# Token-major gates and branch projections, and two section sums moved into a norm wait

**Trace summary.** The page is one execution under the profiler, slowest core; times in us unless marked ns, Lnnn a source line. Parts: engine busy times, 40 slices in busy tenths (PEclk is TensorE's granted clock), DMA queues, the critical chain, the costliest instruction groups (busy, mean ns, idle before and its releaser), DMA issues. The chain is left out here.

```text
span 1530.5 us, 26227 instructions
## 1 busy us (share of the span) xinstructions
PE 1516.4 (99%) x9471; PEld 1369.6 (89%) x9471; DVE 1297.7 (85%) x1492; ACT 958.7 (63%) x1103; POOL 29.2 (2%) x45
## 2 busy tenths in 40 slices
PE   8999999999999999999999999999999999999997
PEld 7999999999999999999988888888888888888886
DVE  7997788687774798778599999999999999999998
ACT  3535445444443534544398788888878788788785
POOL 0000000000000000000010000000000000000100
PEclk9999999999999999999999999999999999999999
DMA  9947589388996645778389999999999999999993
GB/s 348 334 147 221 165 281 312 109 277 286 365 387 241 207 138 156 241 268 294 101 301 396 410 394 401 385 366 412 368 382 382 373 410 361 391 375 379 411 393 142
DMA packets 228897, 471.01 MB, mean 308 GB/s; under 512 B 16156, under 2 KB 130004, under 8 KB 228820
## 3 DMA queue, kind: packets, MB, share of 16 engines
q1 hardware_dynamic: 225056, 457.27, 82.5%
q0 software_dynamic: 3488, 12.59, 2.0%
q10 hardware_dynamic: 276, 0.09, 0.0%
HBM read 454.69 MB, written 15.21 MB: 307 GB/s over the span
## 5 line engine op out<-in xcount | busy, mean ns | idle before, releaser
L1215 ACT ACTIVATE split<-raw 128x1024 fp32r<-128x1024 f32 x750 | 783.4, 1061 | 362.7 <-PE psU L665 181.2
L1957 DVE TENSOR_TENSOR split<-raw,split 128x1024 fp32r<-128x1024 f32 x528 | 617.2, 1222 | 22.8 <-ACT split L1215 10.5
L665 PE MATMUL psU<-split,yS 128*128 128x512 f32 x2112 | 484.9, 390 | 0.1
L665 PE MATMUL psU<-hS,split 128*128 128x256 f32 x3840 | 469.4, 284 | 0.1
L665 PEld LDWEIGHTS psU<-split,yS 128*128 128x128 f32 x2112 | 395.0, 188 | 81.9 <-DVE split L1957 0.7
L665 PEld LDWEIGHTS psU<-hS,split 128*128 128x128 f32 x3840 | 463.5, 192 | 2.2 <-issue 1.6
L1450 DVE TENSOR_TENSOR split<-raw,split 128x1024 fp32r<-128x1024 f32 x222 | 265.3, 1220 | 73.3 <-ACT split L1215 73.0
L665 PE MATMUL psA<-split,hidE 128*128 128x512 f32 x1056 | 246.0, 392 | 0.0
L665 PEld LDWEIGHTS psA<-split,hidE 128*128 128x128 f32 x1056 | 196.4, 188 | 40.2
L1528 DVE SCALAR_TENSOR_TENSOR adacc<-raw,cact,adacc 128x1024 f32<-128x1024 f32 x56 | 71.8, 1282 | 3.6 <-DVE adacc L1528 0.5
L665 PE MATMUL psU<-yS,split 128*128 128x256 f32 x576 | 70.1, 283 | 0.0
(11 more groups left out here) (255 smaller groups left out, 852.8 us busy)
## 6 DMA issues: line engine op xcount, KB each, us to landing
raw<-in_moe_w_dram SPq DMA_DIRECT2D x496, 512.0 KB, 5.8
raw<-in_w_in_dram SPq DMA_DIRECT2D x116, 512.0 KB, 5.8
raw<-in_ada_w_dram SPq DMA_DIRECT2D x96, 512.0 KB, 7.4
raw<-in_ffn_w_dram SPq DMA_DIRECT2D x66, 512.0 KB, 8.4
raw<-in_moe_w_dram SPq DMA_DIRECT2D x64, 256.0 KB, 6.2
raw<-in_w_o_dram SPq DMA_DIRECT2D x16, 512.0 KB, 8.5
token_rows<-sc SPq DMA_DIRECT2D x11, 512.0 KB, 12.2
raw<-in_w_br_a_dram SPq DMA_DIRECT2D x8, 512.0 KB, 8.7
```

Source lines behind the costliest of these rows:

```text
L665: return pe.matmul(o, a, b, start=start, stop=stop, skip_group_check=True)
L1215: return act.activation(o, i, ACT.Copy)
L1957: TTN(split[:, slot, 1, :], raw[:, (RAW0 + n) % RAW, :], split[:, slot, 0, :].bitcast(F32), ALU.subtract).then_inc(s_lo, 1)
```

**Timings so far.**

| | us |
|---|---|
| median of 3 runs | 1529.21 (1526.76 to 1532.78) |
| the profiled execution | 1532.37 |
| its span | 1530.5 |
| TensorE (PE) busy | 1516.4 |
| VectorE (DVE) busy | 1297.7 |
| ScalarE (ACT) busy | 958.7 |

**Computes.**

```python
for l in range(DEPTH):
    mod = (c_act @ ada_w[l] + ada_b[l])[:, None, :]
    sh1, sc1, g1, sh2, sc2, g2 = jnp.split(mod, 6, axis=-1)
    h = rmsnorm(x, norm_mix_w[l]) * (1.0 + sc1) + sh1
    x = x + g1 * hybrid_mixer(h, ...)
    h = rmsnorm(x, norm_ffn_w[l]) * (1.0 + sc2) + sh2
    ffn = swiglu(h, ...) if l % 2 == 0 else moe_swiglu(h, ...)
    x = x + g2 * ffn
# in hybrid_mixer: proj = h @ w_in, of which gate_a, gate_b, gate_c are 1024 wide each
merged = sigmoid(gate_a) * (y_a @ w_br_a) + sigmoid(gate_b) * (y_b @ w_br_b) + sigmoid(gate_c) * (y_c @ w_br_c)
return merged @ w_o
```

**Modification.** Gates and branch projections are computed as i and v are: tokens stationary, 512 columns moving (`half_rows`). A branch runs in two halves `hh` of 512 output columns: four gate pieces, then two projection pieces, a bank for each 128 tokens. So `merged` becomes token-major, and `turn_merged` transposes it back, two of its four parts behind the third branch's last gates, two within `w_o`, whose pieces come in another order (`WO_ORDER`).

ScalarE empties a pair of gate banks before it makes high parts more than three pieces further; the branch's input is split when the branch before is through (for the first branch, within the groups u and g). Two of section 4's eight products move from the third branch to the second.

The sums of sections 7 and 6 move from the FFN into layer 1's first norm, ahead of section 11's; they are accumulated in `merged`. That norm adds three of its squares on VectorE as the second norms do, and its six streams go.

The semaphore counts and the plans of banks that follow from this are left out below.

```diff
--- before.py
+++ after.py
+WO_ORDER = [(0, 0), (1, 0), (0, 1), (1, 1), (2, 0), (2, 1), (3, 0), (3, 1)]
...
+NORM_SUMS = [7, 6, 11]
...
-            plan += [((l, "gate" + b, j), "A") for j in range(4)]
-            plan += [((l, "y" + b, j), "D") for j in range(4)]
+            for hh in range(2):
+                plan += [((l, "gate" + b, 2 * hh + tt), "A") for tt in range(TT)]
+                plan += [((l, "y" + b, 2 * hh + tt), "D") for tt in range(TT)]
...
         for b in BRANCHES:
-            gates = [("split", "w_in", l, q * 512, GATE0[b] + 256 * j, 256) for j in range(4) for q in range(2)]
             ada = section() if b != BRANCHES[0] else []
-            for q, gate in enumerate(gates):
-                out += [gate] + ada[q:q + 1]
-            out += [("split", "w_br_" + b, l, 0, 256 * j, 256) for j in range(4)]
-        out += [("split", "w_o", l, q * 512, 256 * j, 256) for j in range(4) for q in range(2)]
+            for hh in range(2):
+                for q in range(4):
+                    out += [("split", "w_in", l, q * 256, GATE0[b] + 512 * hh, 512)] + ada[4 * hh + q:4 * hh + q + 1]
+                out += [("split", "w_br_" + b, l, q * 256, 512 * hh, 512) for q in range(2)]
+        out += [("split", "w_o", l, q * 512, 256 * j, 256) for j, q in WO_ORDER]
...
+        norm_acc = {s: merged[:, 4 * n:4 * n + 4, :].rearrange("p a b -> p (a b)") for n, s in enumerate(NORM_SUMS[:2])}
...
+            def half_rows(banks, nq, x):
+
+                for q in range(nq):
+                    w = next_split()
+                    for tt in range(TT):
+                        for kk in range(2):
+                            for wp, hp in ((0, 0), (1, 0), (0, 1)):
+                                last = mm(banks[tt][:, :], x[:, hp, 2 * q + kk, tt * P:(tt + 1) * P],
+                                          w[wp][:, kk * 512:(kk + 1) * 512], (q, kk, wp, hp) == (0, 0, 0, 0),
+                                          (q, kk, hp) == (nq - 1, 1, 1))
+                    last.then_inc(s_used, 1)
+
+            def turn_merged(l, i, bank):
+
+                pe.wait_ge(s_mg, 8 * l + 4 + 2 * (i // 2) + 2)
+                if i > 1:
+                    pe.wait_ge(s_ml, 4 * l + i - 1)
+                for m in range(2):
+                    col = (2 * i + m) % 4 * P
+                    for tt in range(TT):
+                        row = merged[:, 4 * (i // 2) + 2 * tt:4 * (i // 2) + 2 * tt + 2, :].rearrange("p a b -> p (a b)")
+                        last = pe.transpose(bank[:, m * T + tt * P:m * T + (tt + 1) * P], row[:, col:col + P], ident[:, :])
+                last.then_inc(s_mt, 1)
...
                 def chunk(k):
-                    if l and k == 0:
-                        stream(psU[(units[0] - 1) % 4], FILL_NORM)
                     pe.wait_ge(s_h, 2 * KD * l + k + 1)
...
                 for n, b in enumerate(BRANCHES):
-                    for gg in range(2):
-                        for _ in project(lambda j: (l, "gate" + b, 2 * gg + j)):
-                            pass
-                    for j in range(4):
-                        bank = open_unit((l, "y" + b, j))
-                        if j == 0:
+                    for hh in range(2):
+                        half_rows([open_unit((l, "gate" + b, 2 * hh + tt)) for tt in range(TT)], 4, hS)
+                        if (n, hh) == (2, 1):
+                            scale, spare0 = open_event(("ada", 6 * l + 4))
+                            stat, spare1 = open_event((l, "norm2"))
+                            turn_merged(l, 0, spare0)
+                            turn_merged(l, 1, spare1)
+                        banks = [open_unit((l, "y" + b, 2 * hh + tt)) for tt in range(TT)]
+                        if hh == 0:
                             pe.wait_ge(s_yl, 3 * l + n + 1)
-                        w = next_split()
-                        for m in range(2):
-                            for k in range(4):
-                                last = tile(bank[:, m * T:(m + 1) * T], w, k, k * 256 + m * P,
-                                            m == 0 and k == 0, k == 3, yS)
-                        last.then_inc(s_used, 1)
+                        half_rows(banks, 2, yS)
                     if n == 0:
                         ada_sum(6 * l + 2)
...
+                wo = {}
+                for j, q in WO_ORDER:
+                    if q == 0:
+                        wo[j] = open_unit((l, "wo", j))
+                    w = next_split()
+                    for m in range(2):
+                        if (j, q, m) == (1, 0, 1):
+                            turn_merged(l, 2, spare0)
+                            turn_merged(l, 3, spare1)
+                        for kk in range(4):
+                            if j == 0 and m == 0:
+                                chunk_m(4 * q + kk)
+                            last = tile(wo[j][:, m * T:(m + 1) * T], w, 4 * q + kk, kk * 256 + m * P,
+                                        q == 0 and m == 0 and kk == 0, q == 1 and kk == 3)
+                    last.then_inc(s_used, 1)
+                stat_sum(stat, 2 * l)
...
-                    if pair in FFN_SUMS:
-                        ada_sum(FFN_SUMS[pair])
+                    if pair == FFN_SUM_AT:
+                        ada_sum(FFN_ADA[0])
...
                         stat, _ = open_event((1, "norm1"))
-                        stat_pair(stat, 3, 0)
...
-                stat_pair(stat, 3, 1).then_inc(s_used, 1)
-                for jj in range(2, 4):
-                    stat_pair(stat, 3, jj)
-                ada_sum(DOWN_ADA[0])
+                scale = open_unit(("mod", NORM_SUMS[0]))
+                ada_sum(NORM_SUMS[0], scale, range(5))
+                stat_sum(stat, 1).then_inc(s_used, 1)
+                stat_pair(stat, 3, 3)
+                ada_sum(NORM_SUMS[0], scale, range(5, KD))
+                for s in NORM_SUMS[1:]:
+                    ada_sum(s)
...
                 if "gate" in str(key):
-                    upto = min(upto, SIGNAL[key[0], key[1], 3][2] + 4)
+                    upto = used + 3
...
+            def branch_high(l, n):
+
+                act.wait_ge(s_y, 3 * l + n + 1)
+                src = {"a": AH, "c": UB, "b": YB}[BRANCHES[n]]
+                copy(yS[:, 0, :, :].rearrange("p a b -> p (a b)"), src).then_inc(s_yh, 1)
...
+                        if (g, j) == ("u", 1):
+                            branch_high(l, 0)
...
+                def merged_high(i):
+                    act.wait_ge(s_mt, 4 * l + i + 1)
+                    copy(hS[:, 0, 2 * i:2 * i + 2, :].rearrange("p a b -> p (a b)"), spares[i % 2][:, :]).then_inc(s_mh, 1)
                 for n, b in enumerate(BRANCHES):
+                    if n:
+                        act.wait_ge(s_used, SIGNAL[l, "y" + BRANCHES[n - 1], 3][1])
+                        branch_high(l, n)
...
-                        if j == 0:
-                            act.wait_ge(s_y, 3 * l + {"a": 1, "c": 2, "b": 3}[b])
+                    if n < 2:
+                        high_parts(SIGNAL[l, "y" + b, 3][2] + 3)
+                merged_high(0)
+                merged_high(1)
+                high_parts(SIGNAL[l, "yb", 3][2] + 4)
+                merged_high(2)
+                merged_high(3)
                 norm(l, 1)
...
+                if kind == "used" and key[1] in ("ya", "yb", "yc"):
+                    upto = used + 3
...
                 if second:
                     low_parts(SIGNAL[l, "wo", 3][2] + AHEAD)
                     modulate(6 * l + 4)
+                else:
+                    modulate(NORM_SUMS[0])
                 dve.wait_ge(s_eA, emptied(EVENTS, EVENT_AT[(l, "norm2" if second else "norm1")], "A"))
                 link(dve.reciprocal(rstd[:, :], rstd[:, :]))
-                if second:
-                    modulate(6 * l + 3)
+                modulate(6 * l + 3 if second else NORM_SUMS[1])
...
+                branch_low(0)
...
                 def ada_part(n, ks):
-                    gates = SIGNAL[(l, "gate" + BRANCHES[n], 0)][2] - 2
+                    gates = SIGNAL[(l, "gate" + BRANCHES[n], 0)][2] - 4
                     for k in ks:
-                        if n:
-                            low_parts(gates + k + 1)
+                        low_parts(gates + (min(k + 5, 7) if k < 4 else k + 6))
                         product(6 * l + 2 + n, k)
...
-                low_parts(SIGNAL[l, "gatea", 3][2])
...
+                low_parts(SIGNAL[l, "gatea", 0][2] + 2)
...
                 for n, b in enumerate(BRANCHES):
                     if n:
-                        ada_part(n, range(4))
                         branch_low(n)
-                        ada_part(n, range(4, KD))
+                        ada_part(n, range(2 if n == 2 else 0, 4))
                     for j in range(4):
+                        if n and j == 2:
+                            ada_part(n, range(4, KD))
+                            if n == 1:
```

(70 more changed lines are left out.)

45 lines of the change are left out of this document (21 added, 24 removed).

**Outcome.** Change in run time: -0.5%.

The changed kernel took 1520.84 us, the median of 6 runs (1515.08 to 1524.84), beside 1527.68 for the kernel before (6 runs). (The ratio is the one on record with its interval; the two medians divided give 0.9955.) Forecast were 1520.5, or 0.9943 of the 1529.2 known then. The profiled execution took 1524.84 us, its span is 1523.0.

The account below looks back on a forecast made before the run. PE, busy for 99% of the span, was taken as the bound. Branches with transposes and drains -8.1, FFN -3.7, norm1's clock +2.8 and `w_o` +0.3 gave -8.7 us: 1529.2 to 1520.5, range 1515 to 1526.

Parts of the forecast that it names:

- The far bound of 234.9 ns: Gates and projections: pessimistic price of a 512-column matmul, saving 5.1 us instead of the 12.1 taken.
- 32 transposes: Ahead of `w_o`, both layers: turning `merged` channel-major adds 3.5 us, at 0.109 us each.
- `w_o` waited for nothing (0.3): `w_o`, both layers: PE may wait for the last transposes' copies; 0.3 us taken, bounds 0 and 1.0.
- drains: Branches: four more places where PE changes its kind of work; 0.5 us taken, bounds 0 and 1.0.
- costed at nothing: Branches: VectorE, ScalarE's order and DMA loading were expected to keep ahead of PE, adding 0 us.
- Rivals 2 and 3: Second and third branch: ring or VectorE bounds, 1527.3 us, chance 0.17; ring at a stand, PE stops, 1540.5, chance 0.06.
- Rival 4: Gates and projections: the wide form saves nothing, a 512-column matmul costing two of 256; 1532.6 us, chance 0.05.
- FFN: FFN: two sums leaving save 3.4 us, PE's wait for `mod` before the down projection 0.3; together 3.7.
- VectorE's chain: Layer 1's norm1: restart by this chain between 0.3 us earlier and 0.1 later; 0.0 taken.
- the clock's: Layer 1's norm1: granted clock falls to half, start 2.4 us later, matmuls behind lose 0.4; +2.8, bounds +1.5 and +4.4.
- up to 2.0: Layer 1's first matmuls: loss if the clock stays at half longer than in norm2, instead of 0.4 us.
- Rival 1: Layer 1's norm1: the clock holds, giving -11.5 us, 1517.7; chance 0.22.

Follow-up runs that it names:

- e4: The changed kernel with section 4's two products moved back from the second to the third branch; 1520.69 us, ratio 0.9947.
- e6: The changed kernel with ScalarE making five pieces of high parts, not three, ahead of a pair of gate banks; 1517.68 us, ratio 0.9925.
- e8: The changed kernel with each 512-column matmul of gates and projections done as two of 256; 1531.57 us, ratio 1.0008.
- e2: The kernel before with only the sums of sections 6 and 7 moved from the FFN into norm1; 1526.67 us, ratio 0.9991.
- e5: The changed kernel with 64 columns moving instead of one in every section sum, norm2 waits included; 1514.12 us, ratio 0.9898.
- e3: The changed kernel with 64 columns moving instead of one in norm1's three sums; 1514.19 us, ratio 0.9919.
- e7: The changed kernel with the six streams put back behind norm1's three sums; 1523.17 us, ratio 0.9959.
- e1: The kernel before with the token-major branches alone, sums left in the FFN and norm1's streams kept; 1522.33 us, ratio 0.9952.

**Why the prediction was right, and where it was not.**

**Branches: right, by its own steps.** A pair went from 240.8 to 226.7 ns: 864 of these are 12.2 us, and 12.1 were forecast from the experts' rows. The far bound of 234.9 ns, from groups i and v, was mostly drains: here too a projection run is busy for 5.60 us, 233 ns each, and takes 5.44 from start to start. 32 transposes cost 4 x 0.79 = 3.2 us (3.5). `w_o` waited for nothing (0.3). The layers gained 4.16 + 4.19 = 8.35 us, so 12.2 - 3.2 - 8.35 = 0.65 is left for drains and the rest (0.5). Forecast for the whole part, with `w_o`, was 7.8.

**What was costed at nothing in the branches cost nothing.** Rivals 2 and 3 fall: the third branch got 325 GB/s, more than the 305 of the earlier trace rows, and PE never waited there. The cover is larger than I held: VectorE was busy for 28.45 of the second branch's 32.7 us, where 30.6 were reckoned, and e4 and e6 take some of the cover away and PE still does not wait. Rival 4 falls by e8.

**FFN: right within 0.3, in part by luck.** 3.36 us were gained of 3.7. The two sums left and the wait of the earlier trace rows went. e2 gains all of it: 419.63 - 290.68 = 128.95 us at full clock, where before, without the 0.46 lost to the half clock until 294.0, took 132.65. In the changed kernel's profiled execution a low part came 0.45 us late at 395.87, and the 672 matmuls behind the sum took 419.23 - 337.59 = 81.64 us where e2's took 419.63 - 338.92 = 80.71, so 0.9 was lost. The gain measured thus has 0.46 too much from the clock of before, and lacks most of a microsecond by the late part. ScalarE had just waited 2.08 us for a load of the FFN's weights, and the low part comes behind its copy. A stage that is made shorter asks for the same bytes sooner, and loading shows through here; but of the eight profiled kernels with this FFN only the changed one and e5 have such a wait, so that the shorter stage is its cause is not shown.

**Norm1: the mechanism right, the size too small.** The clock fell where it was forecast, in section 6's sum, and e3 shows that in norm1 the one-column matmuls of the sums let it. VectorE's chain came out as worked out: the pair of `xT` to the reciprocal, with section 7's modulation ahead of it, and the low part ready before PE came, 490.58 - 419.23 = 71.35 us after the start of the down projection; before, PE's first matmul stood at 497.61 - 426.19 = 71.42. The term that was mis-sized is the clock's: +2.8 forecast, 3.6 in the profiled execution. Its two halves missed in opposite senses. The late start cost 2.32 - 0.91 = 1.4 us and not 2.4, because the clock fell 5.1 us after the last dense matmul and not 4.4, so that the end of section 6's sum and section 11's were slow, and not most of both. The matmuls behind cost 2.2 us and not 0.4, because the clock stayed at half for 10.2 us and not for the 6.9 of the earlier trace rows. That this could be longer stood in the bound ("up to 2.0", just under the 2.2), not in the term.

**Rival 1** (the clock holds) did not come about, but e3 makes its case: with the same list and the clock held it runs at 1514.19. The 1517.7 given for it was 3.5 us too high. The profiled execution of before, on which the sum was made, had two falls in its norm2 waits; e3's has none in any norm wait.

**The median.** The difference of the medians, 1527.68 - 1520.84 = 6.8 us, is smaller than the 8.7 forecast, and the median of before has itself moved by 1.5 with three more runs. Between the two profiled executions 7.5 us were gained of 8.7: the layers gave 0.55 more than forecast, the FFN 0.3 less, norm1 cost 0.8 more, and 0.6 lies in the stages that do not differ. The spread is mostly the clock: of 35 runs of the kernel before that were made beside the experiments, 11 had a mean granted clock of 0.999 and took 1526.4 to 1527.0, and 10 had 0.994 or 0.995 and took 1532.3 to 1532.9. Of 49 runs with one-column sums in norm1 (the changed kernel, e2, e4, e6, e7, e8) none reached 0.999; with wide ones (e3, e5) 9 of 11 did.

Without any fall, and with norm1's sums wide, the fastest runs differ by 1526.4 - 1513.9 = 12.5 us. In the medians the changed kernel lies 1520.84 - 1514.19 = 6.6 above e3. Norm1 explains 1.0 to 3.6 of this. Between the two profiled executions, 10.7 us apart, 3.6 lie in norm1, 0.8 in the FFN, and about 3.1 in and behind each of the two norm2 waits, where the clock fell in the changed kernel and held in e3. But both have the same one-column sums there, so these two parts are not shown to come from e3's edit. How often the clock falls in norm2 in either kernel stays open, since only one execution of each has a trace.

**What to carry to other kernels.**

Where matmuls bound a stage and the moving side is short, exchange the operands so that 512 columns move: here that saved 14 ns a pair, 12.2 us against 3.2 for the transposes that it needed, and was the whole gain. Work that is moved into a wait is free only if it keeps PE's clock up: look at the granted clock of the stretch and of the matmuls behind it, and where it falls, let a sum of one column move 64, which costs the same time and held the clock in norm1 here. Before an order of copies is worked out, see whether PE waits without it; in the two orders that were tried here it did not.

**What the runs showed of the hardware.**

**An fp32 matmul of one column and one of 64 take the same time**: a sum of eight of them 1.71 and 1.73 us. With 64 columns the clock stayed at 2.4 GHz in norm1: 1.00 in e3 and e5, against 0.50 in the changed kernel, with PE shown as busy in every microsecond of the slow stretch. In all six profiled kernels with three one-column sums there (the changed one, e2, e4, e6, e7, e8) it fell.

**One-column sums do not always let the clock fall.** In the norm2 waits, with one-column sums, it fell in both layers in the profiles of before, the changed kernel, e1 and e8, for 3.4 to 6.8 us, and in neither layer in those of e2, e3, e4, e6 and e7. What decides between the two is not shown.

**How long the clock stays at half differs between executions with the same instructions on PE there**: 10.2 us in the changed kernel's norm1, 3.4 in e4's, and in layer 0's norm2 6.8 in the changed kernel and none in e3. The Trainium skill, page "TensorE: Matmul & The Clock Gate", section "What's actually happening", says as much of a kernel's start, where the number of slow matmuls changes from run to run; the runs here show it in the middle of a kernel too. So a price taken from one fall is one draw from a range.
